# Hybrid decoder layer on eight cores: update bank before output bank in the gated chunks, the last head's masked products one step earlier, and the second closing column group through the weight ring

### What does this kernel compute?

```python
# gated linear attention, 4 heads, dk 128, dv 256, in chunks
o_inter = (q * exp(b)) @ state
o_intra = attn @ v                      # attn: causal, decayed products of q and k
state   = state * exp(b_last) + (k * exp(b_last - b)).T @ v
o = rmsnorm(o) * norm_w * silu(g)
# sliding window of 128, 16 query heads on 2 key heads, with sinks
p = softmax over 256 keys (masked) and one sink;  o = p @ v
x = layer_norm(ALPHA * x + concat(gla, swa) @ w_out)
x = layer_norm(ALPHA * x + relu(x @ w_up)**2 @ w_down)
```

### What does the change do?

Three edits:

- In `chunk(t)` the update bank is handed out before the output bank. The order of the products stays.
- The first step of head 3's chunks (the masked products) is advanced once before the token loads and before `swa_proj(1)`. In the loop each unit is then followed by exactly one chunk; the second advance after the fifth unit is gone.
- In the closing stage the two ring pieces that are asked for behind group 0 are those of group 1, and the four pieces in the register are those of groups 2 and 3. The order of the products stays.

```diff
                     def chunk(t):
                         half = t // 4
+                        bu = next_bank()
                         bo = next_bank()
                         mm(bo[:, 0:256], At4[half][:, (t % 4) * 128:(t % 4 + 1) * 128], v_tok[hb][:, t, :], True, False)
                         mm(bo[:, 0:256], qtT[hb][:, t * 128:(t + 1) * 128], S_b[:, h, :], False, True)
-                        bu = next_bank()
                         mm(bu[:, 0:256], kd_tok[hb][:, t, :], v_tok[hb][:, t, :], True, True)
...
                 drive(g2)
+                advance(g3)
                 for t in range(4):
                     load_res(t)
                 qs1 = swa_proj(1)
                 for i in range(8):
                     advance(qs1)
                     advance(g3)
-                    if i == 4:
-                        advance(g3)
                     if i >= 4:
                         advance(b1)
                         advance(b1)
...
                     early = [[], []]
+                    ahead = []
                     if rows:
+                        ahead = [down_w(0), down_w(1)]
                         for i in range(4):
                             wv = XR[(p + 1) % 2][:, i * 4096:(i + 1) * 4096].rearrange("p (k n) -> p k n", n=512)
-                            load_piece(f"wo{i}", wv, w_down[s * 8 + 2 + i])
+                            load_piece(f"wo{i}", wv, w_down[s * 8 + 4 + i])
                             early[i // 2].append((None, wv))
                     for q in range(1 if rows else 4):
-                        wd = down_w(q)
+                        wd = ahead[0] if rows else down_w(q)
...
                     if rows:
-                        wds = early + [down_w(3)]
+                        wds = [ahead[1]] + early
...
-                        for wi, _ in wds[2]:
+                        for wi, _ in wds[0]:
                             release_w(wi)
```

### What did one profiled run look like?

One profiled execution on the slowest core, in us unless ns is written; L12 is line 12 of the kernel. 1 busy time (PEld: TensorE's weight loads), 2 busy tenths in 40 slices (PEclk: granted clock), 3 DMA queues, 4 the chain that ended last, 5 costly groups with the idle time before them and its releaser, 6 DMA issues.

```text
span 2781.5 us, 37822 instructions; the slowest of 8 cores (2774.0 to 2781.5 us)
## 1 busy us (share of the span) xinstructions
PE 2726.8 (98%) x14416; PEld 1349.0 (49%) x14416; DVE 1006.6 (36%) x1443; ACT 601.2 (22%) x1247; POOL 125.6 (5%) x227
## 2 busy tenths in 40 slices
PE   7999999999999999999999999999999999999998
PEld 3545773444444444444444676344444444444443
DVE  3643545651212211111248454573211111121248
ACT  3334554231001001001004554332101100100100
POOL 2100000000000000000100000000000000000000
PEclk9999999999999999999999999999999999999999
DMA  9865457534444354444578445734344435444352
GB/s 143 124 97 95 81 100 143 134 80 83 76 76 76 63 89 76 76 67 87 89 123 195 77 83 130 162 84 91 61 87 81 76 61 91 76 76 76 76 107 106
DMA packets 80113, 262.54 MB, mean 94 GB/s; under 512 B 31808, under 2 KB 50752, under 8 KB 51648
## 3 DMA queue, kind: packets, MB, share of 16 engines
q0 software_dynamic: 46320, 211.47, 44.7%
q1 hardware_dynamic: 33616, 48.65, 5.8%
HBM read 448.47 MB, written 16.78 MB: 167 GB/s over the span
## 4 chain that ended last, share of the span: by engine, by line
PE 92%; DVE 2%; ACT 2%; DMA 2%; issue 1%; POOL 0%; DVEq 0%; ACTq 0%; POOLq 0%
PE ps L292 91%; DMA xreg<-w_down 1%; PE ps L295 1%; ACT racc L312 1%; DMA xreg<-xT_prev 1%; ACT rext L312 1%; DVE racc L455 1%; DVE rext L315 0%; DVE racc L323 0%; DVE rexu L315 0%; ACT small L312 0%; DVE S_f L323 0%; DVE racc L315 0%; POOL xreg L335 0%; DVE racc L329 0%
## 5 line engine op out<-in xcount | busy, mean ns | idle before, releaser
L292 PE MATMUL ps<-xreg,wring 128*128 128x512 bf16 (+1 forms) x5568 | 1208.7, 380 | 4.0 <-DVE rexu L323 4.0
L292 PE MATMUL ps<-wring,xreg 128*128 128x512 bf16 (+1 forms) x6432 | 1183.2, 345 | 2.0 <-DVE rexu L323 2.0
L292 PEld LDWEIGHTS ps<-wring,xreg 128*128 128x128 bf16 x6432 | 626.9, 98 | 547.6 <-issue 17.6
L292 PEld LDWEIGHTS ps<-xreg,wring 128*128 128x128 bf16 (+1 forms) x5568 | 539.2, 98 | 650.6 <-issue 16.8
L312 ACT ACTIVATE tmpr<-ps 128x512 f32<-128x512 f32 (+1 forms) x320 | 177.5, 555 | 1423.9 <-PE ps L292 1421.2
L315 DVE TENSOR_TENSOR xreg<-tmpr 128x512 bf16<-128x512 f32 x256 | 177.3, 692 | 703.8 <-ACT tmpr L312 703.8
L315 DVE TENSOR_TENSOR racc<-racc,ps 128x512 f32<-128x512 f32 x240 | 164.7, 687 | 493.2 <-PE ps L292 439.0
L292 PE MATMUL ps<-xreg 128*128 128x512 bf16 (+2 forms) x832 | 176.0, 371 | 3.1 <-DMA xreg<-w_down 3.0
L323 DVE SCALAR_TENSOR_TENSOR racc<-racc,ps 128x512 f32<-128x512 f32 x128 | 87.8, 686 | 220.9 <-PE ps L292 220.9
L323 DVE SCALAR_TENSOR_TENSOR racc<-racc,small,rext 128x2048 f32<-128x2048 f32 (+1 forms) x66 | 149.7, 2274 | 4.6 <-DVE racc L323 2.0
L292 PEld LDWEIGHTS ps<-xreg 128*128 128x128 bf16 x832 | 79.8, 98 | 95.2 <-issue 6.5
(11 more groups left out here) (89 smaller groups left out, 844.5 us busy)
## 6 DMA issues: line engine op xcount, KB each, us to landing
wring<-w_up POOLq DMA_DIRECT2D x64, 1024.0 KB, 9.8
wring<-w_down POOLq DMA_DIRECT2D x60, 1024.0 KB, 9.8
wring<-w_gla POOLq DMA_DIRECT2D x26, 1024.0 KB, 10.0
racc<-x_own SPq DMA_DIRECT2D x16, 1024.0 KB, 13.3
y<-racc SPq DMA_DIRECT2D x15, 1024.0 KB, 4.5
xreg<-xT_prev POOLq DMA_DIRECT2D x16, 512.0 KB, 24.4
xreg<-xT_own POOLq DMA_DIRECT2D x16, 512.0 KB, 17.7
wring<-w_qs POOLq DMA_DIRECT2D x8, 1024.0 KB, 10.5
```

Source lines behind the costliest of these rows:

```text
L292: P.add("pe", lambda h: h.matmul(out, lhsT=lhsT, rhs=rhs, start=start, stop=stop), [lhsT, rhs], [out])
```

### How fast was the old version?

| | us |
|---|---|
| median of 3 runs | 2786.36 (2785.68 to 2789.0) |
| the profiled execution | 2783.01 |
| its span on the slowest core, core 6 | 2781.5 |
| spans of the eight cores | 2774.0 to 2781.5 |
| TensorE busy | 2726.8 |
| VectorE busy | 1006.6 |
| ScalarE busy | 601.2 |

### What happened to the run time?

Change in run time: -0.38%.

The changed kernel takes 2774.58 us (median of six runs) against 2786.55 for the kernel before on the same chip: 12.0 us less by the medians. The ratio is 0.9962, 95% interval 0.9945 to 0.9978, so it is about 0.4% faster. The profiled execution took 2774.1, where that of the kernel before took 2783.01. The forecast was 2775, in a range of 2770 to 2781.5.

A forecast was written before the change was run, and what follows sets the result against it. TensorE, busy 2726.8 of 2781.5 us, bounds the kernel. Pauses 3.6, clock 4.45 and closing group 4.3 (core 4) end 13.2 below 2781.5; with 1.7 for one slow stretch, 11.5: 2786.4 - 11.5 = 2775 us, range 2770 to 2781.5.

The forecast's parts named there:

- The moved step: Last head: the 1.12 us state wait goes; the sixth unit's chunk comes 2.5 us earlier, 1.7 clock and 0.8 pauses.
- Chunk 0's new wait: Last head, first chunk: now due earlier, it waits 0.85 us for VectorE's mask multiplications.
- The eighth score's wait: Last head, last of eight scores: waits 1.6 us for chunk 4's output bank, in place of 1.46.
- The swapped banks: From the sixth unit on: unit waits of 1.02 and 0.98 go, the chunk waits 0.5 for the numerator; 0.54 us won.
- The next period: Period after the chunk 5 to chunk 6 one: longer VectorE and ScalarE chain, 6.5 us, winning nothing on 6.45.
- The output projection's end: Output projection's first unit: 0.9 us of its 0.98 bank wait won, 0.4 given back at the numerator behind it; 0.5 net.
- The pauses: Last head, TensorE pauses: 0.8 + 0.54 + 0.5 = 1.8 us won a pass, 3.6 in both.
- The clock: Last head, unit at the lower clock: 1.70 us lost in the first pass, 2.75 in the second, 4.45 together to win.
- the clock falls at the eighth score all the same: Rival, last head, both passes: the 4.45 stays lost, only 8.75 us won, 2777.6 us; chance 0.17.
- The remaining stretch of 1.7 us: Last head: most clock falls go, but the slowest of eight cores still has one, costing 1.7 us.
- The closing stage: Closing group: the late `w_down` wait and the lower clock behind it go; 5.9 us on core 6, 4.3 on core 4.
- Slower: Rival, heads 0 to 2: the swap makes chunks' first products wait for numerator banks, 21 us on top, 2796; chance 0.04.

The follow-up runs named there:

- second variant: Changed kernel with head 3's masked products one gate group earlier and the denominator's bank handed out before the numerator's: 2775.75 us, ratio 0.9968 against the kernel before.
- the second chip: Chip where the whole change was run again, unaltered, against the kernel before: 2770.73 us against a median of 2783.55.

### Why was the prediction right, step by step?

**The moved step.** Chunk 0's new wait was put at 0.85 and is 0.80 or 0.81. From the start of the head to chunk 4 the steps gave 19.87 and it is 434.33 - 414.34 = 19.99; to the eighth score 22.95 and 22.86; to the sixth unit 23.15 and 23.17. The eighth score's wait was mis-sized, 1.6 against 1.28: the steps have its bank free 3.08 behind the chunk and the seven scores ahead of it done at 1.48, and the trace has 437.20 - 434.33 = 2.87 and 1.59 (434.75 + 1.17 - 434.33).

**The swapped banks.** Chunk 5 to chunk 6 was to be 5.95 and is 446.92 - 440.97 = 5.95; the wait for the numerator is 0.37, not 0.5. The next period was to be 6.5 and is 6.39. The output projection's end was right in size and wrong in place: 0.5 was forecast, and chunk 7 to that unit went from 3.61 to 3.16, which is 0.45. But no 0.4 is given back at a numerator behind it. The wait went instead to the fifth block's scores just ahead, for the unit's copy, 0.90 where the kernel before has 0.30. VectorE comes to that copy late, behind the numerator's multiplication and a mask group, so what bounds the end is an operand and not a bank, a term that the sum does not have. The second variant shows that this chain is the limit.

**The pauses.** The stretch of 45.73 was to become 42 and is 42.13. Less 1.70 of clock it is 1.9 a pass, where 1.8 was the sum; against core 2 of the kernel before, which had no fall there (43.83), it is 1.7.

**The clock.** 4.45 was the sum, from core 6. By the windows view the mean over the eight cores was 4.45 before, the same figure by chance, and is 0.23 now, so 4.2 came back. The rival that the clock falls at the eighth score all the same fails: the one fall of this profile stands behind the output projection's wait of 0.90, and on the second chip one of 16 stands at the eighth score. By the rule of the Trainium skill, "TensorE: Matmul & The Clock Gate", section "A second HAM failure mode: psum-queue depth-cycling", small pauses from the bank rotation should have kept it lost. The trace disagrees here: five pauses of 0.30 to 1.37 us a pass are left (once one of 2.76), and the clock stays at 1.00 in 15 of 16 cases. In the second variant, where nothing but the rotation's order is changed, it falls in 9 of 16, so there the rule holds in part.

**The remaining stretch of 1.7 us.** I gave one half-clock stretch to the slowest core, on top of core 4's 2768.3, which makes 2770.0. On die 1 the one core with a fall in the head, core 6 (1746.95, second pass, 4.82), is the slowest, with 2768.9; on the second chip it is core 0 (5.31 at 1727.75), the slowest there with 2769.2. So the step is right in kind and about 1 us too dear, since the fall need not meet the core that is slowest without it.

**What no step had, and what was luck.** Core 0 has 6.2 us of die 0's clock of 0.81 and is the slowest in place of a core of die 1, with a span of 2772.5, 2.5 over the forecast of 2770.0. From profile to profile the span fell by 2781.5 - 2772.5 = 9.0 us and not by 11.5. That the time came to 2774.6 all the same is because I took the 11.5 off the median of the kernel before, 3.35 above its profiled execution, while the changed kernel's median lies only 0.5 above its own. The two misses, 2.5 up and 2.9 down, cancel. On the second chip, where neither is seen, the change brings 2783.55 - 2770.73 = 12.8, and the sum was 11.5 with the 1.7 and 13.2 without. Whether the clock of 0.81 also lengthened other executions of the kernel before on the result's chip is not on record.

**The closing stage.** 5.9 on core 6, measured 6.3, of which 0.4 lay ahead of the wait; the wait is gone on every core of the changed kernel in this profile. On an average core it is 2.9.

**Core by core.** Core 4 was put at 2768.3 and has 2768.0. Core 6 was put at 2767.5 and has 2768.9. Its stretches from the head's start to the output projection gained 45.73 - 42.12 = 3.6 in the first pass and 47.37 - 42.64 = 4.7 in the second, less 4.82 - 3.63 = 1.2 for the slow unit behind; with 6.3 it is 13.4. It reached the head 0.7 later (413.56 against 412.85), which makes 12.7, and 2781.5 - 2768.9 is 12.6. That later start lies outside the change: the first waits for `xT_prev` differ by up to 2 us between executions (13.8 and 15.8 us on core 0 in the two profiles).

**Slower** needed waits in heads 0 to 2. On cores 0 and 6 TensorE's waits up to 410 us and from 470 to 1700 us have no new row in the changed kernel. What differs lies in `prev_state`, the `xT_prev` waits just named and one for VectorE's line 315 (4.1 to 4.4 us before, 4.2 to 5.1 now on cores 0, 3 and 6), and it differs as much between versions whose heads are the same. The parts add up nearly: 7.4 for the head and 2.9 for the closing stage are 10.3 on the first chip, and the whole is 11.8 on the second; of the 1.5 between them I can show no cause.

### What carries over to other kernels?

Where a busy TensorE stands at several banks in turn, take the pace of the engines behind it first: when their chain sets the period, the order of hand-out only chooses where the pause lies, and the best place is in small parts, each beside a dense group, since a long pause beside sparse products can cost the clock as well. But look first whether the wait is for a bank at all: a wait for an operand does not move with the rotation. When a transfer comes too late and its issue can't move, let the first products read what lands first. And take the sum from several cores, because the slowest one shows the worst case of each term.

### What did the runs show of the hardware that I had not expected?

- Most of a small edit's gain was clock: the moved step took about 1 us of pauses away and 3.6 us of lower clock. The sixth unit behind the scores ran in part at 1.2 GHz in 15 of 16 cases behind pauses of 1.12 and 1.46 us with sparse products between, in 12 of 16 behind 1.12 and 1.28 (once 1.57), in 4 of 16 behind 1.42 alone, and in none of 68 behind 1.28 to 1.37 alone. Seven single pauses of 1.77 to 2.56 us brought it; yet 1.50, 1.65, 1.90, 1.94 and 2.76 on other cores did not. So it isn't the length of one pause alone that decides, and no run here says what else does.
- One die can be granted 0.81 of the clock in bursts of 6 to 10 us while the other has 1.00: 4.3 to 6.2 us in all, more than most of the edits here. On the result's chip die 0's mean span is 2770.9 to 2771.8 in all five executions of the changed kernel in which it counts, die 1's 2765.9 to 2767.5 in five; in a sixth die 1 has 2780.5, at a granted clock of 0.993. On the second chip the same kernel doesn't show it. Its cause stays open.
- DMA transposes queued behind four token loads took up to 15.4 us to land, where the first one, ahead of them, took 2.4, and they held VectorE, not TensorE: the pause showed up at a score, 16 us after the issue of the transpose (1711.9 to 1728.07).
